# Moving three weight slots and one activation region by 32 to 128 bytes in a two-block transformer kernel

## What was changed

The three slots are set one by one. Slot n begins `OFFSET + STEP * (n + 1)` bytes into its 8192 bytes, and the half slots begin 64 bytes after that. What follows the slots is moved up by 512 bytes, which leaves its remainder as it was, and `B_AT` by 64 more, with all that lies in it and behind it. The reserved part of the POOL queue is cut to 8192 bytes to make room; the start of the usable memory keeps its remainder.

| tiles | remainder before | after |
|---|---|---|
| `weight0`, `weight1`, `weight2` | 64, 64, 64 | 32, 64, 96 |
| `half_weight0`, `1`, `2` | 0, 0, 0 | 96, 0, 32 |
| `h_T`, `y_a`, `y_b`, `hidden16` to `21` | 64 | 64 |
| region `B_AT` (`branch`, `h2_T`, `hidden0` to `15`, `early_weight2`, `3`) | 64 | 0 |
| region `M_AT` (`mem_T`, `k_x`, `q_x`, `sum_S`, `hidden_hi0` to `15`) | 64 | 0 |
| `last_part` | 0 | 64 |
| `early_weight0`, `1` | 0 | 0 |

```diff
+STEP = 32
...
     parts_at = usable.at
-    parts = [None] * SPLIT
+    parts, half_weights = [None] * SPLIT, []
     for n in range(SPLIT):
-        parts[(turn_of[index["ffn_out", 0]] + n) % SPLIT] = usable.pair(f"weight{n}", [P, UNIT])
-    usable.at += OFFSET
-    here = Map(nc, parts_at + OFFSET, usable.at)
-    half_weights = [here.pair(f"half_weight{n}", [P, UNIT]) for n in range(SPLIT)]
+        at = parts_at + OFFSET + 8 * UNIT * n + STEP * (n + 1)
+        parts[(turn_of[index["ffn_out", 0]] + n) % SPLIT] = Map(nc, at, at + 8 * UNIT).pair(f"weight{n}", [P, UNIT])
+        half_weights.append(Map(nc, at + OFFSET, at + OFFSET + 8 * UNIT).pair(f"half_weight{n}", [P, UNIT]))
+    usable.at = parts_at + 8 * UNIT * SPLIT + 512 + OFFSET
...
     H_AT = Y_AT + 16384 + OFFSET
-    B_AT = H_AT + 32768
+    B_AT = H_AT + 32768 + OFFSET
...
-    nc = bacc.Bacc("TRN2", target_bir_lowering=False, num_devices=1)
+    nc = bacc.Bacc("TRN2", target_bir_lowering=False, num_devices=1, dynamic_dma_scratch_size=8192)
```

## The computation

```python
# first block
h = rms_norm(x);  mem_h = rms_norm(mem)                  # 512 x 1024, 256 x 1024
c_glu, c_gate, d_q, d_k, d_v, d_gate, x_q, x_gate, merge = split(h @ w_in)
y_conv = (silu(layer_norm(causal_conv31(glu(c_glu)))) * silu(c_gate)) @ w_conv_proj
y_mem  = (cross_attention(x_q, mem_h @ w_mem_kv) * silu(x_gate)) @ w_x_proj
y_diff = (differential_attention(d_q, d_k, d_v) * silu(d_gate)) @ w_diff_proj
x = x + (sigmoid(merge_0) * y_conv + sigmoid(merge_1) * y_diff + sigmoid(merge_2) * y_mem) @ w_out
# second block
x = layer_norm(x);  h = x * (1 + scale) + shift          # modulated from c
p = h @ w_in_2
y_a = gmlp_spatial_gating(p[:, :1024]);  y_b = rwkv7_time_mix(p[:, 1024:])
x = layer_norm(ALPHA * x + gate * (concat(y_a, y_b) @ w_out_2))
h = x * (1 + scale2) + shift2
f = (silu(h @ w_ffn_in[:, :2816]) * (h @ w_ffn_in[:, 2816:])) @ w_ffn_out
x = layer_norm(ALPHA * x + gate2 * f)
```

## Baseline

| tiles | remainder |
|---|---|
| `weight0`, `weight1`, `weight2` | 64 |
| `half_weight0` to `2`, `last_part` | 0 |
| `h_T` and the third normed rows (region `H_AT`), `y_a`, `y_b`, `hidden16` to `21` | 64 |
| region `B_AT`: `branch`, second normed rows `h2_T`, `hidden0` to `15`, `early_weight2`, `3` | 64 |
| region `M_AT`: `mem_T`, `k_x`, `q_x`, `sum_S`, `hidden_hi0` to `15` | 64 |
| `early_weight0`, `1` | 0 |

### Profiler output for the unedited kernel

How to read it: one execution, slowest core, us unless ns; L and a number is a source line. 1 busy time by engine, 2 the same in 40 slices (tenths; PEclk the granted TensorE clock), 3 DMA queues, 4 the chain that set the end, 5 groups by cost and what they waited for, 6 DMA issues and landing times.

```text
span 1570.8 us, 25892 instructions
## 1 busy us (share of the span) xinstructions
PE 1518.1 (97%) x10408; PEld 1252.6 (80%) x10408; DVE 1093.5 (70%) x1898; ACT 749.5 (48%) x1253; POOL 191.9 (12%) x159
## 2 busy tenths in 40 slices
PE   7999999999999999999999999988898999999998
PEld 6878786888888877777788888767767899989886
DVE  5999994666655478758544747886547978867556
ACT  5544455535522477747632625654424544444223
POOL 2435364500010000000004000000000000000000
PEclk9999999999999999999999999999999999999999
DMA  6323243454465323232424232210002233433331
GB/s 220 94 86 120 90 147 108 160 165 146 147 184 182 116 86 95 90 111 81 147 95 142 74 121 81 81 43 4 3 29 86 90 108 106 123 97 121 101 98 54
DMA packets 45798, 166.18 MB, mean 106 GB/s; under 512 B 5280, under 2 KB 5408, under 8 KB 45680
## 3 DMA queue, kind: packets, MB, share of 16 engines
q1 hardware_dynamic: 43056, 155.95, 30.8%
q0 software_dynamic: 2624, 8.59, 1.9%
HBM read 162.42 MB, written 2.10 MB: 105 GB/s over the span
## 4 chain that ended last, share of the span: by engine, by line
PE 79%; DVE 15%; ACT 3%; issue 2%; DMA 0%; SPq 0%; DVEq 0%; ACTq 0%
PE bank L643 24%; PE bank L645 24%; PE bank L644 23%; DVE bank L2390 7%; PE bank L1366 1%; PE bank L1218 1%; ACT scratch L654 1%; DVE small L2416 1%; DVE x_rows L2390 1%; PE bank L1197 1%; DVE scratch L2387 0%; DVE weight_lo L699 0%; PE bank L1463 0%; ACT weight_hi L691 0%; DMA x_in<-in_x 0%
## 5 line engine op out<-in xcount | busy, mean ns | idle before, releaser
L691 ACT ACTIVATE weight_hi<-raw 128x1024 fp32r<-128x1024 f32 x195 | 205.8, 1057 | 384.6 <-PE bank L645 381.1
L643 PE MATMUL bank<-h_T_hi,weight_hi 128*128 128x512 f32 (+1 forms) x848 | 342.0, 403 | 2.8 <-DVE conv_in L2387 2.1
L699 DVE TENSOR_TENSOR weight_lo<-raw,weight_hi 128x1024 fp32r<-128x1024 f32 x138 | 168.8, 1224 | 238.6 <-ACT weight_hi L691 238.6
L645 PE MATMUL bank<-h_T_hi,weight_lo 128*128 128x512 f32 (+1 forms) x848 | 329.8, 389 | 0.0
L644 PE MATMUL bank<-h_T_lo,weight_hi 128*128 128x512 f32 (+1 forms) x848 | 329.2, 388 | 0.0
L643 PEld LDWEIGHTS bank<-h_T_hi,weight_hi 128*128 128x128 f32 x848 | 160.1, 189 | 43.2 <-issue 8.5
L2390 DVE SCALAR_TENSOR_TENSOR bank<-conv_in,columns,bank 128x512 f32<-128x512 f32 x240 | 181.4, 756 | 8.3
L644 PEld LDWEIGHTS bank<-h_T_lo,weight_hi 128*128 128x128 f32 x848 | 160.3, 189 | 33.5 <-issue 3.6
L645 PEld LDWEIGHTS bank<-h_T_hi,weight_lo 128*128 128x128 f32 x848 | 159.8, 188 | 33.8
L699 POOL TENSOR_TENSOR weight_lo<-raw,weight_hi 128x1024 fp32r<-128x1024 f32 x57 | 141.8, 2488 | 154.1 <-ACT weight_hi L691 154.1
L643 PE MATMUL bank<-h_T_hi,half_weight_hi 128*128 128x256 f32 (+1 forms) x240 | 79.1, 330 | 0.0
(11 more groups left out here) (500 smaller groups left out, 3193.0 us busy)
## 6 DMA issues: line engine op xcount, KB each, us to landing
raw<-in_weights SPq DMA_DIRECT2D x289, 512.0 KB, 3.5
x_in<-in_x SPq DMA_DIRECT2D x4, 512.0 KB, 5.8
x_rows<-in_x POOLq DMA_DIRECT2D x4, 512.0 KB, 4.9
out<-x_rows SPq DMA_DIRECT2D x3, 512.0 KB, 2.6
mem_in<-in_mem POOLq DMA_DIRECT2D x2, 512.0 KB, 4.2
ln_rows<-in_ln_g POOLq DMA_DIRECT2D x4, 256.0 KB, 4.4
ln_rows<-in_ln_b POOLq DMA_DIRECT2D x4, 256.0 KB, 5.1
silu_row<-in_c POOLq DMA_DIRECT2D x1, 512.0 KB, 6.6
```

The lines of the kernel that those rows point to most:

```text
L643: pe.matmul(o, lhs[0], rhs[0], start=start, stop=False, skip_group_check=onto)
L645: return pe.matmul(o, lhs[1], rhs[0], start=False, stop=stop, skip_group_check=onto)
L691: act.activation(weight_parts(u)[0][:, :], raw[u % RAW][:, :], ACT.Copy).then_inc(*weight_hi.up(u))
L699: engine.tensor_tensor(lo[:, :], raw[u % RAW][:, :], view(hi[:, :]), ALU.subtract).then_inc(*ready.up(u))
```

## Measured

New time over old: 1.0132, so slower.

| | before | after |
|---|---|---|
| median | 1571.37 us (4 runs, 1570.42 to 1573.23) | 1592.78 us (4 runs, 1591.32 to 1593.83) |
| profiled execution, span | 1572.88, 1570.8 us | 1591.75, 1589.7 us |
| granted clock | 0.995 | 0.997 |

The change makes the kernel 21.4 us slower: ratio 1.0132, interval 1.012 to 1.0145.

The account below looks back on a forecast made before the run. PE bounds the kernel in the stretches read, through its distance between matmuls. Known states 2.9 us plus unseen states 12.3 us gave 15.2 us, added to the median 1571.79: 1587.0 us; range 1566 to 1599, forecast's own 1578 to 1595.

Parts of the forecast that it names:

- the small edits: Moved `M_AT`, engines on moved tiles, shorter POOL queue reserve: costed at nothing; without cover, 5 us a burst of loads.
- a sum of 0: Rival for the whole kernel, following the skill's rule: the addresses do nothing, 1571.8 us; chance 0.12.
- the odd slots: Slots 32 or 96 off nearly all operands: 3,688 matmuls, 0 to 24.6 us, taken at the middle, 12.3 us.
- Agreement mod 128 is good: `mm3` matmuls of 512 columns: equal remainders mod 128 good, a difference of 64 bad by 6.7 ns; reversed at 256 columns.
- 64 and minus 64 are one case: Assumption on stationary against moving operands mod 128: the sign of a difference of 64 makes no difference.
- the known part: Matmuls moving between good and bad states already in the trace: net 432 to the bad state, 2.9 us.
- Nothing gives time back: Claim that the added 15.2 us stands undiminished, since PE is the bound in each of the stretches read.
- three later stretches: 64 us of projections and merges, 116 us of last product, nearly all of 187 us of feed-forward: PE busy throughout.
- One unit of three at 233.3, two between: Sign in projections after 785 us: one unit of three at 233.3 ns a step, the others between 226.7 and 233.3.
- A third of `sum_S` at 120: Sign under `sum_S`, 256 columns: a third of the matmuls should stand at 120 ns.
- `last_part` down to 389: Sign at `last_part`, 512 columns: it comes to agree and should come down to 389 ns.
- PE busy grows by what the span grows: Sign in the profile after: PE's busy time and the span grow alike, at the same clock and counts.

Follow-up runs that it names:

- the control: Against the changed kernel, slots and `B_AT` put back where they stood, keeping the smaller POOL queue reserve and the 512-byte shift; 1571.47 us, ratio 0.9996.

## Afterwards

### Why the prediction was right and wrong

**Right.** PE's distance from one matmul to the next is what the change moved; addresses alone do it at the same clock and counts, by up to 6.7 ns at either width; the small edits cost nothing (the control). 1592.78 us lies in the range. The Trainium skill says in "SBUF — State Buffer", section "Who interferes with whom", that "PE and ACT never wait on anyone". The prediction read this as a sum of 0, and this case's traces do not agree with that reading: the same instruction takes 226.7 or 233.3 ns a step by where its operands lie. Whether PE waits there for another engine no run shows.

**The size of the odd slots.** The prediction took the middle of its bounds, 3.33 ns for 3,688 matmuls, 12.3 us. Measured: 21.0 us over 3,733, 5.6 ns each, near the upper end of 24.6; at 512 columns 6.1 ns in the mean where the pair had been good, from 5.7 at a distance of 160 to 6.5 at 96. The argument for the middle, that 32 lies midway between 0 and 64, was no evidence: every odd multiple of 32 seen is about as bad as 64.

**The rule.** "Agreement mod 128 is good" failed. In the kernel before, every pair that agreed mod 128 agreed mod 256 as well, so the trace could not tell the two apart. At 512 columns 128 costs about 5 ns, which the middle slot pays under `h_T` (3.1 us) and `last_part` shows at 395. "64 and minus 64 are one case" failed as well: plus 64 costs 6.7 ns, minus 64 2.2 to 3.4. With the half slots of 256 columns, these make the known part 8.3 us where the prediction had 2.9.

The trace of before held signs against the rule that the prediction passed over. The 281 ns of the early units were read as a mixture of a pair at 276 and a pair at 283. By their starts no pair is good: sixty matmuls of the pair that differs by 64 (mod 256 by 192) take 7.06 us, 117.7 ns each, and sixty of the pair that agrees take 7.20 us, 120 ns each, against 113.3 in the earlier trace rows:

```profile
893.55 0.28 PE L643 MATMUL bank<-h_T_hi,early_weight_hi 128*128 128x256 f32 x1
...
900.61 0.28 PE L643 MATMUL bank<-h_T_hi,early_weight_hi 128*128 128x256 f32 x1
...
1219.41 0.28 PE L643 MATMUL bank<-h_T_hi,early_weight_hi 128*128 128x256 f32 x1
...
1226.61 0.28 PE L643 MATMUL bank<-h_T_hi,early_weight_hi 128*128 128x256 f32 x1
```

Nor is the pattern of the earlier trace rows the same in every group: `mem_T` agrees and has 400 ns, though its steps average 227.0.

**"Nothing gives time back"** failed for the first 300 us. The prediction quoted three later stretches and let them speak for all. The stretch from 60 to 200 us (columns as in the earlier trace rows) in the control:

```profile
60.00:200.00 140.00, 137.97 (x620) 112.81 (x619) 133.97 (x187) 60.66 (x83) 65.38 (x27) 1.00 0.31 98
```

and after the change:

```profile
60.00:200.00 140.00, 140.00 (x615) 112.23 (x614) 133.93 (x188) 61.06 (x84) 64.52 (x27) 1.00 0.32 98
```

PE's waits in the first 304.6 us of the control (us in total, times, longest):

```profile
PE bank L1029 <- ACT conv_out L1790: 3.4, 1, 3.4
PE bank L644 <- DVE conv_in L2388: 2.0, 2, 1.3
```

and up to the same matmul, 305.5 us, after the change:

```profile
PE bank L1029 <- ACT conv_out L1790: 0.8, 1, 0.8
```

DVE is busy for 134 of 140 us in both, and PE alone for longer: its longer steps shorten its waits for the convolution, 3.4 to 0.8 and 2.0 to none. The `branch` matmul at which that stage is over, in the control:

```profile
304.65 0.39 PE L644 MATMUL bank<-branch_hi,weight_hi 128*128 128x512 f32 x1
```

and after the change:

```profile
305.47 0.40 PE L644 MATMUL bank<-branch_hi,weight_hi 128*128 128x512 f32 x1
```

Counted from PE's first matmul (at 10.03 and 9.82 us) to this one, 6.8 us of added steps came out as 1.0 us. From there to the last matmul 22.6 us came out as 22.5: there the prediction's argument held to within 0.2 us. The slots alone and all slots 128 up show the same, 7.0 and 6.3 us of steps for 1.5 and 1.3 us of time up to this matmul. The region alone, which leaves the first stage's `h_T` units as they were, lost nothing on the way.

**How the sum came so near.** The terms were too small by 14 us, and 6 to 8 us were given back that the prediction did not take off. Two errors of opposite sign left a miss of 5.8 us; that it is no larger is luck.

**What would show it.** "One unit of three at 233.3, two between": all three at 233. "A third of `sum_S` at 120": all its slots between 117.8 and 119.6 in the mean. "`last_part` down to 389": 395. "PE busy grows by what the span grows": 25.2 against 18.9. The profile of the kernel before has a stretch at a granted clock of 0.70 and 0.80 between 240 and 254 us that neither the control's nor the changed kernel's has, so the two spans shown first, 18.9 us apart, are no measure of the loss; the medians are.

### What to carry to other kernels

Where PE is the bound, compare the distance between starts, not the durations, across groups of one shape: where they differ at the same clock, look at where stationary and moving operand lie relative to each other, here mod 256. A period or a symmetry read from one layout is only as good as the distances it contains; a kernel with three slots can measure three distances in one run. And a term that lengthens PE's steps counts in full only where PE is the bound, which has to be looked up for each stage that holds its matmuls.

### What the runs showed of the hardware

Steps of `mm3` (type fp32r, a new stationary operand for each matmul) by distance mod 256, at a granted clock of 1.00, in long stretches:

| distance | 512 columns | 256 columns |
|---|---|---|
| 0 | 226.7 ns | 119 to 120 |
| 64 | 233.3 | 113.3 or 117.8 |
| 128 | 232 to 233 | 118 to 119 |
| 192 | 229 to 230 | 113.3 or 117.8 |
| 32, 96, 160, 224 | 232 to 234 | 117 to 120 |

At 512 columns a unit falls into the state of its own distance within about six steps. At 256 columns, distances of 64 and 192 have two states that hold for stretches of up to 168 matmuls and come back in each. In the half slots the products of 512 columns before them go with the state; in the early units both states stand at the same addresses. What picks one, and why distances repeat with 256 bytes, stays open: no run looks into it.
